# The last projection with positions on the partitions, and x transposed inside the delta rule

## The chip, the cores and the metric

The kernel runs on one core of a Trainium2 chip. The metric is the device time of one execution in microseconds. The kernel before took 3122.69 us (median of 3 runs, 3117.15 to 3126.64).

## The reference

Two layer blocks are computed on x, 1024 positions of 1024 features, in float32. The change is in the second block:

```python
def _layer(x, norm_gain, w_in, ..., w_up_a, w_up_b, w_out):
    xn = _rms(x, norm_gain)
    proj = einsum('bsd,dp->bsp', xn, w_in)
    ...                                          # conv, silu, l2 norms of q_a and k_a
    o_a = _gated_delta_rule(q_a, k_a, v_a, g, beta)   # 16 chunks of 64 positions, 4 heads
    y_a = (_rms(o_a, dn_out_gain) * silu(z_a)) @ w_up_a
    o_b = _stick_breaking(q_b, k_b, v_b) * silu(z_b)
    y_b = o_b @ w_up_b
    merged = gates[..., :1024] * y_a + gates[..., 1024:] * y_b
    return x + merged @ w_out                    # the last projection
```

## The kernel before

x stands in SBUF as `c.x` with features on the partitions ([128, 8 tiles of features, 1024 positions]), and so does everything that is multiplied. A float32 product is made of three products in the 32-bit round format: rounded activations by rounded weights, the activations' rest by rounded weights, rounded activations by the weights' rest. `Weights` (from L97) loads a weight tile of [1024 rows, 128 columns] into a slot of `w_raw`, GpSimd makes `w_hi` (L160) and `w_lo` (L163) from it, and TensorE multiplies it (L279): the weights are the stationary operand, 512 positions stream, and each tile of 128 output features takes 48 products (8 row blocks, 3 terms, 2 halves of the positions) into two PSUM banks in turn.

Stages are blocks of code, and all engines meet at a block's end. At the end of the second layer there are three. `merge` makes the gated sum `merged`, 8 tiles of features, rounded into `h_hi` and with its rest in `h_lo`. VectorE takes each tile from four PSUM banks (L2176, L2178, L2182), banks 0 to 3 and 4 to 7 in turn. TensorE starts the first tile of the last projection in the same block (`multiply_early`), in banks 0 and 1. `add_product` makes the other 7 tiles and adds each onto `c.x` (L526). `finish` transposes `c.x` on TensorE with the identity (L556, 8 transposes of 128x128 for 128 positions), ScalarE copies them out of PSUM (L565), and SyncE stores 512 KB for each of 8 position tiles (L571); its two buffers and the order of the steps set its pace.

The delta rule is one block in software-pipelined turns j (`TURNS` = 4, each of 256 positions, or four chunks of 64). Each engine's instructions are written out by hand in the order that they are issued, and the lists `DELTA_PE`, `DELTA_DVE` and so on number them for the semaphores. In turn j an inverse is built in five levels: x products (L3695), a mask on VectorE (L3960), the transpose of t (L3709) in bank 2 with its copy by ScalarE (L3865), t products (L3703), an addition on VectorE (L3968). Beside it the state of turn j-1 ("tail") is carried through its four chunks: products with the state (L3733, L3740), ScalarE's copies (`take_rest` L3872, `take_new` L3877, `take_out` L3885), the new state on VectorE (L3974). Turn -1 only prepares turn 0: scores of the keys (L3677), ScalarE's exponential of `dn_a` (L3925), GpSimd's and VectorE's products that give `dn_ab`. In each turn the exponential for the next turn stands between levels 2 and 3 in ScalarE's queue. It needs VectorE's L3952 on `dn_a`, which needs GpSimd's L3646, which needs the four loads of `dn_a` (L2935).

All loads and stores here are SyncE's, in its program order. The output `dn_o` has two buffers r; `take_out` of a chunk with b = 0 waits until the store of that buffer from the turn before has landed. In turn j SyncE asks for both stores of turn j-2 (L3560) after the loads of q and v.

## Time and profile before

| what | value |
|---|---|
| runs | 3117.15, 3122.69, 3126.64 us |
| profiled execution | 3120.36 us, of which the span of the trace is 3118.6 us |
| TensorE busy | 2951.2 us, 95% of the span |
| GpSimd, VectorE, ScalarE busy | 1042.4, 1536.0, 766.0 us |
| mean granted TensorE clock | 0.982 of full speed |
| delta rule's block | about 2403.5 to 2558.5 us from the span's start |
| merge's last tile and the last projection | 3011.2 to 3099.2 us |
| finish | 3100.8 us to the end of the span |

Engines are named PE (TensorE's matmuls), PEld (its weight loads), DVE (VectorE), ACT (ScalarE), POOL (GpSimd), SPq (SyncE's queue, where a row's duration is that of the issue). The times of one profiled execution are absolute positions on the span; busy time is averaged over stages that have different limits, so the 95% says little about the two places above, where TensorE waits.

### The profile page before, as it was taken

The numbers are of one execution on the slowest core, as the hardware profiler recorded it, in microseconds if no ns is written. First come the engines' busy times: TensorE is split into PE (matmuls) and PEld (weight loads), VectorE is DVE, ScalarE is ACT, GpSimd is POOL, SyncE is SP. The second block draws the span as 40 slices with busy tenths as digits, with TensorE's granted clock in tenths as the row PEclk, the third lists the DMA queues.
The fourth block names the chain that finished last, engine by engine and source line by source line (L and its number), as shares of the span: only waits on it lengthen the run. The fifth ranks groups of instructions, "written<-read, shape, count | busy, mean of one in ns | idle before, by whom it ended". The sixth has DMA issues, their size and how long they took to land. (4 is left out here: it accounts for less than half of the span.)

```text
span 3118.6 us, 48840 instructions
## 1 busy us (share of the span) xinstructions
PE 2951.2 (95%) x20526; PEld 2341.4 (75%) x20526; DVE 1536.0 (49%) x1539; ACT 766.0 (25%) x1098; POOL 1042.4 (33%) x531
## 2 busy tenths in 40 slices
PE   7998888999999989999999999999998899978898
PEld 6776777778878757788888888777886778855687
DVE  6554443333475253741615245777677323378640
ACT  5432222320011032100100001333323323256301
POOL 1331113344344412444444444311212444300242
PEclk9999999999999999999999999999999899999999
DMA  6243432442141101111111111122234334321231
GB/s 211 72 135 113 98 88 73 132 124 68 49 127 54 54 27 41 47 47 47 47 47 47 47 47 47 34 84 73 81 105 126 104 92 129 109 73 42 80 103 73
DMA packets 326263, 249.66 MB, mean 80 GB/s; under 512 B 46050, under 2 KB 293017, under 8 KB 326090
## 3 DMA queue, kind: packets, MB, share of 16 engines
q1 hardware_dynamic: 325834, 247.08, 26.7%
q8 instruction: 133, 2.18, 0.3%
q14 instruction: 40, 0.33, 0.0%
q10 hardware_dynamic: 256, 0.07, 0.0%
HBM read 187.86 MB, written 59.12 MB: 79 GB/s over the span
## 5 line engine op out<-in xcount | busy, mean ns | idle before, releaser
L160 POOL TENSOR_TENSOR w_hi<-w_raw,ones 128x1024 fp32r<-128x1024 f32 x170 | 412.1, 2424 | 1308.3 <-PE ps L279 823.8
L279 PE MATMUL ps<-h_hi,w_hi 128*128 128x512 f32 x2224 | 709.1, 400 | 6.8 <-POOL w_lo L176 3.7
L279 PE MATMUL ps<-h_lo,w_hi 128*128 128x512 f32 x2224 | 686.5, 390 | 0.0
L279 PE MATMUL ps<-h_hi,w_lo 128*128 128x512 f32 x2224 | 686.4, 390 | 0.0
L279 PEld LDWEIGHTS ps<-h_hi,w_hi 128*128 128x128 f32 x2224 | 416.0, 188 | 124.2 <-issue 36.9
L279 PEld LDWEIGHTS ps<-h_lo,w_hi 128*128 128x128 f32 x2224 | 418.1, 188 | 88.4
L279 PEld LDWEIGHTS ps<-h_hi,w_lo 128*128 128x128 f32 x2224 | 418.0, 188 | 88.2
L163 POOL TENSOR_TENSOR w_lo<-w_raw,w_hi 128x1024 fp32r<-128x1024 f32 x170 | 445.5, 2621 | 13.3
L653 ACT CAST hid_hi<-w_raw 128x512 f32 (+1 forms) x64 | 39.7, 621 | 574.1 <-DVE w_raw L681 574.1
L176 POOL TENSOR_TENSOR w_lo<-w_raw,w_hi 128x1024 fp32r<-128x1024 f32 x30 | 73.1, 2438 | 305.1 <-ACT w_hi L171 305.1
L279 PE MATMUL ps<-branch_hi,w_hi 128*128 128x512 f32 x512 | 162.3, 398 | 6.0 <-POOL w_lo L163 2.2
L279 PE MATMUL ps<-hid_hi,w_lo 128*128 128x512 f32 x512 | 161.6, 397 | 0.0
L279 PE MATMUL ps<-branch_lo,w_hi 128*128 128x512 f32 x512 | 161.2, 396 | 0.0
L279 PE MATMUL ps<-hid_lo,w_hi 128*128 128x512 f32 x512 | 161.2, 396 | 0.0
L279 PE MATMUL ps<-branch_hi,w_lo 128*128 128x512 f32 x512 | 160.2, 394 | 0.0
L279 PE MATMUL ps<-hid_hi,w_hi 128*128 128x512 f32 x512 | 159.9, 393 | 0.0
L681 DVE SCALAR_TENSOR_TENSOR w_raw<-w_raw 128x512 f32<-128x512 f32 x64 | 142.3, 2262 | 0.0
L697 DVE TENSOR_TENSOR x_t<-x_t,ps 128x1024 f32 (+1 forms) x24 | 29.3, 1221 | 221.1 <-PE ps L279 221.1
L3377 DVE RECIPROCAL p_root<-p_root 128x1024 f32<-128x1024 f32 x16 | 104.8, 6547 | 36.3 <-ACT p_root L3231 36.1
L279 PEld LDWEIGHTS ps<-branch_hi,w_hi 128*128 128x128 f32 x512 | 95.4, 188 | 31.8 <-issue 7.6
L279 PEld LDWEIGHTS ps<-hid_hi,w_hi 128*128 128x128 f32 x512 | 96.1, 188 | 23.9
L279 PEld LDWEIGHTS ps<-branch_hi,w_lo 128*128 128x128 f32 x512 | 96.1, 188 | 23.8
(449 smaller groups left out, 3902.3 us busy)
## 6 DMA issues: line engine op xcount, KB each, us to landing
w_raw<-in_w_in_dram SPq DMA_DIRECT2D x91, 512.0 KB, 5.0
w_raw<-in_w_up_dram SPq DMA_DIRECT2D x32, 512.0 KB, 4.1
w_raw<-in_w_down_dram SPq DMA_DIRECT2D x32, 512.0 KB, 4.1
kv_raw<-in_w_kv_dram SPq DMA_DIRECT2D x16, 512.0 KB, 5.0
mix_gates<-mix_sig SPq DMA_DIRECT2D x16, 512.0 KB, 3.0
mix_gate_b<-mix_gates SPq DMA_DIRECT2D x32, 256.0 KB, 4.1
mix_gates<-w_raw SPq DMA_DIRECT2D x16, 512.0 KB, 2.8
x_in<-in_x_dram SPq DMA_DIRECT2D x8, 512.0 KB, 9.1
```

What stands on the lines that cost most here:

```text
L160: pool.tensor_tensor(c.w_hi[:, s], c.w_raw[:, s], c.ones[:].unsqueeze(1).broadcast_to([P, KT, P]), ALU.mult).then_inc(c.w_rounded, 1)
L163: pool.tensor_tensor(c.w_lo[:, s], c.w_raw[:, s], c.w_hi[:, s].bitcast(F32), ALU.subtract).then_inc(c.w_split, 1)
L176: eng.tensor_tensor(c.w_lo[:, s], c.w_raw[:, s], c.w_hi[:, s].bitcast(F32), ALU.subtract).then_inc(c.w_split, 1)
L279: last = pe.matmul(o, w[:, s, k], a[:, k - offset, (half + h) * width:(half + h + 1) * width], start=(k == kts[0] and w is c.w_hi and a is ...
L653: act.copy(hid_hi[:, k, h * HALF:(h + 1) * HALF].rearrange("p a n -> p (a n)"), relu[:, h]).then_inc(rounded, 1)
L681: dve.scalar_tensor_tensor(out=relu[:, h], in0=relu[:, h], scalar=0.0, in1=relu[:, h], op0=ALU.max, op1=ALU.mult).then_inc(squared, 1)
L697: dve.tensor_tensor(rows, rows, c.ps[:, 4 + 2 * u:6 + 2 * u, :].rearrange("p b n -> p (b n)"), ALU.add).then_inc(down_free[u], 1)
L3377: v.mark(dve.reciprocal(root[:], root[:]))
```

## The change

`finish` goes away. In the last projection the roles of the operands are swapped: 128x128 tiles of `h_hi` and `h_lo` are stationary, and 512 columns of a weight row block stream, so that positions are on the output's partitions. The projection runs in two halves of the output columns. Half 0 goes over the row blocks k outside and the 8 position tiles t inside, all 8 PSUM banks open; half 1 goes over t outside and k inside, with the same split weights, which now all stay in SBUF. Weights are loaded as row blocks of [128, 1024] and split by GpSimd one after the other. VectorE adds each finished bank to a tile of x that was loaded from DRAM, already transposed, and SyncE stores it. Row blocks 0 and 1 are multiplied in merge's block; the second four banks are first waited for.

x is transposed in the delta rule's block: 16 groups of four transposes (`turn_x`), each copied by ScalarE (`take_x`) and stored to DRAM (`store_x`, 256 KB). Groups 0 to 6 stand in turn -1, behind the scores on TensorE and behind the exponential on ScalarE; groups 7 to 15 stand one to a level in turns 0, 1 and (one) 2, behind the t products, in bank 2, and TensorE waits for ScalarE's copy before the next transpose of t (`x_kept`). Before turn 0's first products TensorE waits for group 6. A copy waits until the store six groups before it has landed.

The delta rule's output stores are asked for earlier: buffer 0 of turn j-1 in turn j, after the load of `dn_left`, and buffer 1 of turn j-2 ahead of the loads of q and v. The first loads of the next stage's weights stand behind all x stores.

```diff
@@ finish() is removed, and this class is added @@
+class LastProjection:
+    def __init__(self, c, w, merged):
+        self.c, self.w, self.merged = c, w, merged
...
+        self.out = [at(c, 49152 + 2048 * t, f"last_out{t}", [P, HALF]) for t in range(TILES)]
...
+    def fetch(self, sp, k):
+        wait(sp, self.split, k - 1)
+        sp.dma_start(self.raw[k % 2], self.w[k * P:(k + 1) * P, :]).then_inc(self.loaded[k % 2], 16)
+    def load_first(self, sp):
+        for k in range(4):
+            self.fetch(sp, k)
+    def split_row(self, pool, k):
+        pool.wait_ge(self.loaded[k % 2], 16 * (k // 2 + 1))
+        pool.tensor_tensor(self.hi[k], self.raw[k % 2], c.ones[:, 0:1].broadcast_to([P, D]), ALU.mult).then_inc(self.rounded, 1)
+        pool.wait_ge(self.rounded, k + 1)
+        pool.tensor_tensor(self.lo[k], self.raw[k % 2], self.hi[k].bitcast(F32), ALU.subtract).then_inc(self.split, 1)
+    def split_some(self, pool, n):
+        c, end = self.c, self.merged.t0 + self.merged.total
+        for k in range(n):
+            pool.wait_ge(c.tile_done, end - n + k + 1)
+            self.split_row(pool, k)
+        self.split_row(pool, n)
+    def products(self, pe, half, k, t):
+        cut = slice(half * HALF, (half + 1) * HALF)
+        for a, w in ((c.h_hi, self.hi), (c.h_lo, self.hi), (c.h_hi, self.lo)):
+            last = pe.matmul(c.ps[:, t], a[:, k, t * P:(t + 1) * P], w[k][:, cut], start=k == 0 and a is c.h_hi and w is self.hi,
+                             stop=k == KT - 1 and w is self.lo, skip_group_check=True)
+    def multiply_early(self, pe, parts, hi, lo, before, banks):
+        for k in range(2):
+            before(k)
+            pe.wait_ge(self.split, k + 1)
+            for t in range(TILES):
+                if k == 0 and t == TILES // 2:
+                    banks(True)
+                self.products(pe, 0, k, t)
+    def run(self, out):
+        with c.nc.Block() as block:
+            @block.sync
+            def _(sp):
+                def part(src, half, t):
+                    return src[t * P:(t + 1) * P, half * HALF:(half + 1) * HALF]
+                def load_x(half, t):
+                    wait(sp, self.stored[t], 16 * half)
+                    sp.dma_start(self.out[t][:], part(c.scratch["x_turned"], half, t)).then_inc(self.x_in[t], 16)
+                def store(half, t):
+                    sp.wait_ge(self.taken, half * TILES + t + 1)
+                    sp.dma_start(part(out[0], half, t), self.out[t][:]).then_inc(self.stored[t], 16)
+                for k in range(4, KT):
+                    self.fetch(sp, k)
+                    for t in (2 * k - 8, 2 * k - 7):
+                        load_x(0, t)
+                for t in range(TILES):
+                    store(0, t)
+                for t in range(TILES):
+                    load_x(1, t)
+                for t in range(TILES):
+                    store(1, t)
+            @block.gpsimd
+            def _(pool):
+                for k in range(3, KT):
+                    self.split_row(pool, k)
+            @block.tensor
+            def _(pe):
+                for k in range(2, KT):
+                    pe.wait_ge(self.split, k + 1)
+                    for t in range(TILES):
+                        last = self.products(pe, 0, k, t)
+                        if k == KT - 1:
+                            last.then_inc(self.done, 1)
+                for t in range(TILES):
+                    pe.wait_ge(self.taken, t + 1)
+                    for k in range(KT):
+                        last = self.products(pe, 1, k, t)
+                    last.then_inc(self.done, 1)
+            @block.vector
+            def _(dve):
+                for n in range(2 * TILES):
+                    t = n % TILES
+                    dve.wait_ge(self.done, n + 1)
+                    dve.wait_ge(self.x_in[t], 16 * (n // TILES + 1))
+                    dve.tensor_tensor(self.out[t][:], self.out[t][:], c.ps[:, t], ALU.add).then_inc(self.taken, 1)
@@ in merge(), the tensor engine after its last tile @@
-                for h in range(2):
-                    pe.wait_ge(scaled[h], 2 * KT - 2)
-                following.multiply_early(pe, [([c.ps[:, 0], c.ps[:, 1]], range(KT))], c.h_hi, c.h_lo, before)
+                def banks(last):
+                    for h in range(2):
+                        pe.wait_ge(scaled[h], 2 * KT if last else 2 * KT - 2)
+                banks(False)
+                following.multiply_early(pe, [([c.ps[:, 0], c.ps[:, 1]], range(KT))], c.h_hi, c.h_lo, before, banks)
@@ in delta_rule() @@
+X_FIRST, X_SLOTS = 7, 6
+    x_bank = [0, 1, 3, 4, 5, 7, 2] + [2] * (2 * TILES - X_FIRST)
+    def x_between(j, level, body):
+        n = X_FIRST + 4 * j + level
+        if n < 2 * TILES:
+            body(n)
...
+            def store_x(n):
+                t, half = divmod(n, 2)
+                sp.wait_ge(x_taken, n + 1)
+                sp.dma_start(turned_x[t * P:(t + 1) * P, half * HALF:(half + 1) * HALF], x_tile[n % X_SLOTS]).then_inc(
+                    x_stored[n % X_SLOTS], 16)
+
             inputs.load(sp, "k", 1)
+            for n in range(X_FIRST):
+                store_x(n)
             for j in range(TURNS):
...
                 if j >= 2:
                     product(sp, "s3", j - 2)
+                    store(j - 2, 1)
                     inputs.load(sp, "q", j)
                     inputs.load(sp, "v", j)
-                    for r in range(2):
-                        store(j - 2, r)
                 if j + 1 < TURNS:
                     fill(sp, "kd1", j)
                     inputs.load_left(sp, j + 1)
+                if j:
+                    store(j - 1, 0)
+                if j + 1 < TURNS:
                     mask(sp, "qk", j)
                     inputs.load_h(sp, j + 1)
+                for level in range(4):
+                    x_between(j, level, store_x)
+            for q in range(X_SLOTS):
+                sp.wait_ge(x_stored[q], 16 * len(range(q, 2 * TILES, X_SLOTS)))
             following.load_first(sp)
-            for j in range(TURNS - 2, TURNS):
-                for r in range(2):
-                    store(j, r)
+            store(TURNS - 2, 1)
+            for r in range(2):
+                store(TURNS - 1, r)
...
+            def turn_x(n):
+                t, half = divmod(n, 2)
+                for k in range(4):
+                    last = pe.transpose(ps[:, x_bank[n], k * P:(k + 1) * P], c.x[:, 4 * half + k, t * P:(t + 1) * P], c.ident[:])
+                last.then_inc(x_turned, 1)
+
+            def x_kept(n):
+                pe.wait_ge(x_taken, n + 1)
...
                     mask(pe, "ab", j)
+                    if j == 0:
+                        x_kept(X_FIRST - 1)
                     x_products(j)
...
                     mask(pe, "xm1", j)
                     t_products(j)
+                    x_between(j, 0, turn_x)
...
                     mask(pe, "t1", j)
                     x_products(j)
+                    x_between(j, 0, x_kept)
                     turn_t(j, 2)
...
+                if turn < 0:
+                    for n in range(X_FIRST):
+                        turn_x(n)
...
+            def take_x(n):
+                act.wait_ge(x_turned, n + 1)
+                wait(act, x_stored[n % X_SLOTS], 16 * (n // X_SLOTS))
+                act.copy(x_tile[n % X_SLOTS], ps[:, x_bank[n]]).then_inc(x_taken, 1)
...
                     act.activation(up_a, up_a, ACT.Exp).then_inc(copied, 1)
+                if turn < 0:
+                    for n in range(X_FIRST):
+                        take_x(n)
                 if now:
+                    x_between(j, 2, take_x)
                     product(act, "tr3", j)
                     turned(j, 2)
                     take_k(j, 1)
@@ in second_block() @@
-    out_weights = residual_weights(c, d["w_out_2"][0])
-    merge_2(out_weights)
-    add_product(c, "out_2", out_weights, (c.h_hi, c.h_lo))
-    finish(c, out)
+    last = LastProjection(c, d["w_out_2"][0], merge_weights)
+    merge_2(last)
+    last.run(out)
```
TensorE in turn -1 and the first three levels of turn 0, before (ident is the identity, dn_t, dn_ab and dn_x the inverse's operands):

```order
L3677 MATMUL ps<-dn_k_14284 64x64 x16
L3695 MATMUL ps<-dn_t_16988,dn_ab 64x64 x16
L3709 MATMUL ps<-ident,dn_t_16988 128x128 x4
L3703 MATMUL ps<-dn_x,dn_tt_16996 64x64 x16
L3695 MATMUL ps<-dn_t_16988,dn_ab 64x64 x16
L3709 MATMUL ps<-ident,dn_t_16988 128x128 x4
L3703 MATMUL ps<-dn_x,dn_tt_16996 64x64 x16
```

and now, in the same place:

```order
L3789 MATMUL ps<-dn_k_14284 64x64 x16
L3796 MATMUL ps<-ident,x_t 128x128 x28
L3816 MATMUL ps<-dn_t_16988,dn_ab 64x64 x16
L3830 MATMUL ps<-ident,dn_t_16988 128x128 x4
L3824 MATMUL ps<-dn_x,dn_tt_16996 64x64 x16
L3796 MATMUL ps<-ident,x_t 128x128 x4
L3816 MATMUL ps<-dn_t_16988,dn_ab 64x64 x16
L3830 MATMUL ps<-ident,dn_t_16988 128x128 x4
L3824 MATMUL ps<-dn_x,dn_tt_16996 64x64 x16
L3796 MATMUL ps<-ident,x_t 128x128 x4
```

28 transposes of x stand between the scores and turn 0, and four more behind the t products of each level.

SyncE from the load of `dn_left` in turn 1 to the one in turn 2, before (second_oa is the output in DRAM):

```order
L2922 DMA dn_left<-second_left 128x4x256
L2928 DMA dn_up_h<-second_beta_decay 64x2x256 x2
L2935 DMA dn_a<-second_beta_decay 64x8x64 x4
L2918 DMA dn_grown<-second_grown 128x4x256
L2954 DMA dn_k_14292<-second_k 128x4x256
L2954 DMA dn_q_14285<-second_q 128x4x256
L2954 DMA dn_v_14286<-second_v 128x4x256
L3560 DMA second_oa<-dn_o 128x4x128 x2
L2922 DMA dn_left<-second_left 128x4x256
```

and now:

```order
L3008 DMA dn_left<-second_left 128x4x256
L3658 DMA second_oa<-dn_o 128x4x128
L3014 DMA dn_up_h<-second_beta_decay 64x2x256 x2
L3663 DMA x_turned<-w_raw 128x512 x4
L3021 DMA dn_a<-second_beta_decay 64x8x64 x4
L3004 DMA dn_grown<-second_grown 128x4x256
L3040 DMA dn_k_14292<-second_k 128x4x256
L3658 DMA second_oa<-dn_o 128x4x128
L3040 DMA dn_q_14285<-second_q 128x4x256
L3040 DMA dn_v_14286<-second_v 128x4x256
L3008 DMA dn_left<-second_left 128x4x256
```

The store of buffer 0 has moved ahead of the loads of dn_up_h, dn_a, dn_grown, dn_k, dn_q and dn_v, the store of buffer 1 ahead of those of dn_q and dn_v, and four stores of x stand between.

TensorE at the end of the program, before:

```order
L279 MATMUL ps<-h_hi,w_hi 128x512 x2
L279 MATMUL ps<-h_lo,w_hi 128x512 x2
L279 MATMUL ps<-h_hi,w_lo 128x512 x2
L70 REGISTER_ALU
L70 COMPARE_AND_BRANCH
L479 UNCONDITIONAL_BRANCH
L551 UNCONDITIONAL_BRANCH
L556 MATMUL ps<-ident,x_t 128x128 x64
```

and now (last_w7h and last_w7l are the split row block 7):

```order
L588 MATMUL ps<-last_w6h,h_hi 128x512
L588 MATMUL ps<-last_w6h,h_lo 128x512
L588 MATMUL ps<-last_w6l,h_hi 128x512
L588 MATMUL ps<-last_w7h,h_hi 128x512
L588 MATMUL ps<-last_w7h,h_lo 128x512
L588 MATMUL ps<-last_w7l,h_hi 128x512
L603 UNCONDITIONAL_BRANCH
```

No transpose is left at the end; the products of one (k, t) go to one bank, three in succession, where before two banks took turns.

## Rows read from the trace of the kernel before

**Rows 1.** The page's span; the last chain in order of time (start, us, what).

```profile
span 3118.6 us, 48840 instructions
...
3111.75 2.66 DMA out_dram<-out_tok
...
3114.49 1.01 ACT out_tok L565
```

**Rows 2.** Timeline, end of the last projection (start, us, what, count, idle before).

```profile
3098.59 0.61 PE L279 MATMUL ps<-h_hi,w_lo 128*128 128x512 f32 x2
3099.24 1.22 DVE L526 TENSOR_TENSOR x_t<-x_t,ps 128x1024 f32<-128x1024 f32 x1 [9.66 <-PE ps L279]
```

**Rows 3.** Timeline, TensorE and VectorE around merge's last tile.

```profile
3011.15 0.70 PE L279 MATMUL ps<-h_hi,w_hi 128*128 128x512 f32 x2
...
3022.76 0.70 PE L279 MATMUL ps<-h_hi,w_hi 128*128 128x512 f32 x2 [0.47 <-PEq L2094]
...
3014.85 0.68 DVE L2176 TENSOR_TENSOR mix_gate_b<-mix_gate_b,ps 128x512 f32<-128x512 f32 x1
```

**Rows 4.** Timeline, GpSimd in the same stretch.

```profile
3011.39 2.39 POOL L160 TENSOR_TENSOR w_hi<-w_raw,ones 128x1024 fp32r<-128x1024 f32 x1 [0.45 <-PE ps L279]
3013.86 2.74 POOL L163 TENSOR_TENSOR w_lo<-w_raw,w_hi 128x1024 fp32r<-128x1024 f32 x1
```

**Rows 5.** Loads of the last projection's weights, microseconds from issue to landing.

```profile
DMA to landing us min/median/max: 3.3/4.2/7.5
```

**Rows 6.** Timeline, TensorE, products of 512 columns into one bank in pairs.

```profile
1124.74 3.60 PE L2778 MATMUL ps<-xa_prob_t,xa_v 128*128 128x512 f32 x8
```

**Rows 7.** Timeline, the delta rule's first microseconds.

```profile
2403.54 1.72 PE L3677 MATMUL ps<-dn_k 128*64 128x64 f32 x32 [3.89 <-PEq L3033]
...
2407.05 0.63 ACT L3925 ACTIVATE dn_a<-dn_a 128x512 f32<-128x512 f32 x1 [1.93 <-DVE dn_a L3952]
...
2410.30 2.64 SPq L2935 DMA_DIRECT2D dn_a<-second_beta_decay  x4
...
2410.32 1.13 PE L3695 MATMUL ps<-dn_t,dn_ab 64*64 64x64 f32 x32 [5.07 <-DVE dn_ab L4023]
...
2412.53 0.58 ACT L3865 COPY dn_tt<-ps 128x512 f32<-128x512 f32 x1 [4.86 <-PE ps L3709]
```

**Rows 8.** Windows: busy us of PE, PEld, DVE, ACT, POOL, PEclk, DMA share, GB/s.

```profile
3104.00:3108.00 4.00, 2.06 (x17) 1.58 (x16) 0.00 (x0) 2.02 (x2) 0.00 (x0) 1.00 0.72 286
20.00:25.00 5.00, 4.07 (x18) 3.70 (x18) 2.72 (x5) 3.72 (x10) 0.00 (x0) 0.52 0.36 140
25.00:30.00 5.00, 0.63 (x2) 0.56 (x3) 4.80 (x8) 4.98 (x7) 0.00 (x0) 0.82 0.01 2
...
2409.00:2427.00 18.00, 13.50 (x248) 11.17 (x248) 6.12 (x13) 4.08 (x7) 8.33 (x9) 0.50 0.47 120
```

**Rows 9.** Timeline, GpSimd waiting for the loads of dn_a.

```profile
2420.11 1.04 POOL L3646 TENSOR_TENSOR dn_a<-dn_a,decay_col 128x512 f32<-128x512 f32 x1 [6.48 <-DMA dn_a<-second_beta_decay]
```

**Rows 10.** Timeline, turn 1, level 3.

```profile
2450.29 0.63 ACT L3925 ACTIVATE dn_a<-dn_a 128x512 f32<-128x512 f32 x1 [0.34 <-DVE dn_a L3952]
...
2450.34 0.66 PE L3709 MATMUL ps<-ident,dn_t 128*128 128x128 f32 x4
```

**Rows 11.** Timeline, turn 2: TensorE, then ScalarE and SyncE; turn 3 the same place.

```profile
2481.25 1.97 PE L3740 MATMUL ps<-dn_q,dn_state 128*128 128x64 f32 x8 [4.27 <-ACT dn_o L3885]
...
2485.91 0.66 PE L3709 MATMUL ps<-ident,dn_t 128*128 128x128 f32 x4
...
2511.47 1.10 PE L3740 MATMUL ps<-dn_q,dn_state 128*128 128x64 f32 x8
...
2514.43 0.66 PE L3709 MATMUL ps<-ident,dn_t 128*128 128x128 f32 x4
...
2480.82 0.37 ACT L3885 COPY dn_o<-ps 128x256 f32<-128x256 f32 x1 [4.25 <-DMA second_oa<-dn_o]
...
DMA to landing us min/median/max: 2.3/4.6/9.4
```

57 lines of the change are left out of this document (29 added, 28 removed).

## The prediction

> **What bounds the kernel now.** I read the page's busy table first (TensorE 95% of the span), then the last chain in order of time, then the timelines of the two stretches in which TensorE does not have its work in a row: the program's end and the delta rule.
>
> At the end, the last product ends at 3098.59 + 0.61 = 3099.20 [rows 2] and the span at 3118.6 [rows 1]: 19.4 us in which TensorE has 64 transposes. The chain there repeats one step: a copy of 1.01 us, a store that lands 2.66 us after it, the next copy. The last copy ends at 3115.50; with the landing that is 3118.16, so 0.4 us lie between the last landing and the end.
>
> In the delta rule's turn 2, ScalarE's copy of `dn_o` waits 4.25 us for a store of that buffer, and TensorE 4.27 us for the copy [rows 11]. Afterwards the clock is low: the four groups from L3740 to the next L3709 take 2485.91 - 2481.25 = 4.66 us, against 2514.43 - 2511.47 = 2.96 us in turn 3.
>
> At the block's start TensorE scores for 1.72 us, then idles 5.07 us until turn 0 at 2410.32 [rows 7], and the granted clock is 0.50 of full speed over 2409 to 2427 [rows 8], which is 1.2 GHz against 2.4: nearly the whole of turn 0.
>
> **The end of the program.** The number and the shape of the products stay: 384 of 512 columns. The last 336 now take 3099.20 - 3022.76 = 76.4 us [rows 2, 3], 0.227 us each, with no gap; I keep that pace. After the last product there now come VectorE's addition of 512 columns out of PSUM (0.68 us, the nearest row is L2176 [rows 3]), a store of 256 KB, and the end. Stores of this size landed in 2.3 to 9.4 us [rows 11], those of twice the size in an otherwise empty queue in 2.66 [rows 1]; the last store has the queue to itself, so I take 2.5. Sum 0.1 + 0.7 + 2.5 + 0.4 = 3.7 us for 19.4: **-15.7**.
>
> Against it, row block 0 goes over all eight banks. Merge's last tile is in banks 4 to 7. TensorE starts at 3011.15, has 12 products in banks 0 to 3 (2.7 us, to 3013.9), and then waits for VectorE's last take, which ends at 3014.85 + 0.68 = 3015.5 [rows 3]: **+1.7**. The barrier's 0.47 us stays (before it stood at 3022.76); the one ahead of `finish` is within the 19.4.
>
> Next is whether the weights come in time. GpSimd needs 3013.86 + 2.74 - 3011.39 = 5.2 us for a row block while VectorE is busy beside it [rows 4], and TensorE 24 x 0.227 = 5.45. Row block 1 starts when merge's last tile is done, as tile 1 did, and is split at 3016.6, when TensorE, in need of it at 3015.5 + 2.7 = 3018.3, is not yet there. Block 2 is split by 3021.8, needed at about 3024.3. Block 3 is held back by the block's barrier: GpSimd starts it at about 3024 and ends at 3029.2, TensorE needs it at 3029.8. So there is no wait, with 0.6 us to spare, growing by 0.3 for each row block. The load of block k is asked for when block k-2 is split, one row block (5.2 us) ahead. Loads of the same 512 KB land in 3.3 to 7.5 us, in the middle 4.2 [rows 5], under 5.2. At the upper end the pace is 7.5 for four row blocks, at most 4 x 2.05 = 8 us. I take the middle, **0**.
>
> Three products in succession now accumulate in one bank. No row has that in this format. Bounds: nothing, or a product's whole 0.39 us (0.61 us for two that start 0.227 apart [rows 2]) where 0.227 counts now, 0.16 x 384 = 62 us. The nearest row has 8 passes of 512 columns that accumulate in pairs in one bank: 3.60 us for 8 [rows 6], 0.45 each, no more than two passes of this kind at 0.227. I take **0**.
>
> Together **-14.0**.
>
> **The delta rule, turn -1 and turn 0.** 28 transposes follow the scores on TensorE, in what was idle time. At the low clock 16 of them kept TensorE busy most of the 4.07 us in 20 to 25 us [rows 8], about 0.23 each; at the full clock four take 0.66 us [rows 10]. ScalarE copies groups behind the exponential, which ends at 2407.68 [rows 7], 0.58 us each and about half a microsecond apart. Group 6 also needs group 0's store to have landed: copied at 2408.3, issued, and 2.5 us later, 2411.1; its own copy ends at 2411.7. Turn 0 starts there and not at 2410.32: **+1.4**. Nothing else was near this wait before.
>
> TensorE is then busy from 2403.54 to past 2410. In turn 2 the full clock was back 4.7 us after the work had resumed without a gap [rows 11], so I expect it by 2409, and turn 0 at full clock. A level takes 4.60 us in turn 0 before (three levels from 2410.32 at half clock); with the x products, the transpose and the t products each 0.44 us shorter it takes 3.3. The four transposes of a level stand where TensorE waits for VectorE's addition (0.5 us) and cost nothing there; `x_kept` is met just when the next transpose would start. Three levels give back 3 x 1.3 = 3.9.
>
> Then `dn_a` is late. Its loads were issued at 2410.30 [rows 7] and landed at 2420.11 [rows 9]. They now stand behind seven stores, to be issued from about 2412.2 on, with up to 1.8 MB ahead of them: landing about 2422.2, GpSimd's 1.04 us, VectorE's 0.7, the exponential 0.63, group 9's copy 0.58 (it stands behind the exponential), and only then the transpose of level 4, at 2425.2, with the fast levels ready for it at 2422.1. This takes back 3.1, and the fifth level, once past it, gains a bit over 1 against a turn that was then coming back to full clock. Start of turn 1 by this sum: 1.4 - 3.9 + 3.1 - 1.0 = **-0.4**. Bounds: -2.5 with the loads in time, +4.6 with the clock still low (below).
>
> **Turns 1 and 2.** TensorE is nearly always busy there, so four groups in turn 1 cost 4 x 0.53 = 2.1, and group 15 in turn 2 costs 0.5. In level 3 of turn 1 the exponential ran from 2450.29 to 2450.92 while the transpose of t began at 2450.34 [rows 10]; with the copy of group 13 behind it the transpose starts at 2451.5, of which 0.5 is the group's own time: +0.7. So **+2.8** in turn 1 (bounds +0.5, if gaps of about 1.8 us in that turn take them up, and +4).
>
> The wait in turn 2 goes. Buffer 0's store is asked for when chunk 1's output is copied, some 24 us ahead of the copy that needs it; even 9.4 us to landing is in time. What is late next there is VectorE's new state, with which the copy ends as TensorE arrives. -4.3 for the wait, -1.7 for the clock, +0.5 for group 15: **-5.5**. The next stage's weights are loaded some 13 us later, but GpSimd splits them only near 2530: hidden; without that cover it would be about 5 us.
>
> The delta rule: -0.4 + 2.8 - 5.5 = **-3.1**.
>
> **Sum.** 3120.36 - 14.0 - 3.1 = 3103.3 for the profiled execution, which is 2.3 under the median. I forecast **3104**.
>
> **Rivals.**
> 1. *The half clock stays through turn 0.* For it: 18 us at 0.50 with TensorE 75% busy [rows 8]. Against it: transposes alone, 2.06 of 4 us, kept 1.00 near the end, and at the start the clock rose after a run of transposes (0.52 in 20 to 25, 0.82 in 25 to 30) [rows 8]. Price: the transposes' last group later by 0.6, each level 0.4 longer (0.9 us of transposes for 0.5 of addition), 0.7 at the exponential, no gain of 1.3 a level: turn 1 starts at +4.6. Time 3120.4 - 14.0 + 4.6 + 2.8 - 5.5 = **3108**.
> The Trainium skill, TensorE: Matmul & The Clock Gate, PE-mode transpose, says that the full clock does not engage for transposes, since they do not count as busy in the same way. By that rule this rival holds. The rows just named speak against it for holding the clock and, less sharply, for raising it.
> 2. *The stores' order does not free the copy*, because the store waits in a queue that x's stores now fill. Against it: the 24 us. Price 6.0: **3109**.
> 3. *The row blocks come late* (loads at 7.5 us): **3111**.
> 4. *Slower than before.* The three products in one bank do not overlap. At the whole price, 62 us, the time is **3166**; it decides from 17.1 / 384 = 0.045 us a product. Against it: rows 6.
> 5. *Turn 0 and 1 cost more* (stores of x hold up `dn_a` or a copy by 3 to 4 us): **3107**.
>
> **How the numbers follow.** Forecast 0.60, rival 1 0.14, rival 2 0.05, rival 3 0.09, rival 4 0.04, rival 5 0.08. No change is within 0.3% (9.4 us) of the median, the least that a measurement here tells apart: above 3113.3 it is no gain. Faster needs only that most of the 14 us comes: 0.87. Same 0.09 (rival 3 with another one, or a small rival 4), slower 0.04. Range: below, turn 0 with its loads in time (-2), turn 1's gaps (-2), some execution scatter: 3096. Above, rivals 1 to 3 and 5: 3112.
>
> **What would show it.** The span's end about 3.7 us after the last product, with no transpose there; a wait of 1.7 us on TensorE after the first 12 products of the last projection and none for GpSimd after it, 0.227 us a product; clock 1.00 in turn 0 and a ScalarE or VectorE wait for `dn_a` in it; no ScalarE wait for `second_oa`; turn 2 near 29 us. Wrong would be products further apart than 0.23 us, clock 0.50 after the 28 transposes, or waits for the split of row blocks 3 to 7.

## The result, and the profile after

The kernel after takes 3112.47 us (median of 10 runs, 3105.20 to 3119.45), the kernel before 3122.88 us beside it (10 runs). The ratio is 0.9969 with a 95% interval of 0.9961 to 0.9978, so 10 us less, 7 to 12. The forecast was 3104 with a range up to 3112: the direction was right, and 8 us of the expected 19 (from the median) did not come. The profiled execution of after took 3119.45 us, the longest of its ten. So its span, 3117.6 us, hardly differs from the 3118.6 of before, and one trace alone says too little. A second one, of the same kernel, follows with the experiments.

First the chain that ended last in after, read in order of time (start, us, what).

```profile
3035.80 78.61 PE ps L588 x336
...
3114.43 0.69 DVE last_out L656
```

The span ends at 3117.6. The last product ends where VectorE's addition begins, about 3114.41, and 3.2 us remain, where there were 19.4 [rows 1, 2]. The 336 products before it take 78.61 us, where the same number took 76.4 [rows 2, 3].

Next the timeline around the hand-over from the merge (start, us, engine, line, what, count, idle before).

```profile
3027.08 0.47 PE L588 MATMUL ps<-w_hi,h_hi 128*128 128x512 f32 x1 [1.12 <-DVE mix_gate_b L2262]
...
3034.43 0.39 PE L588 MATMUL ps<-w_lo,h_hi 128*128 128x512 f32 x1
...
3034.66 0.39 PE L588 MATMUL ps<-w_hi,h_hi 128*128 128x512 f32 x1
...
3035.80 0.48 PE L588 MATMUL ps<-last_w2h,h_hi 128*128 128x512 f32 x1 [0.30 <-PEq L2177]
...
3036.34 0.39 PE L588 MATMUL ps<-last_w2l,h_hi 128*128 128x512 f32 x1
...
3036.58 0.40 PE L588 MATMUL ps<-last_w2h,h_hi 128*128 128x512 f32 x1
```

TensorE waits 1.12 us at its thirteenth product for VectorE's take of the merge's last bank, and 0.30 at the block's barrier; nothing here waits for GpSimd. The starts tell the pace: 0.23 apart while the moving operand is `w_hi` or `w_lo` (rows 0 and 1 of the weights), 0.24 with `last_w2l` and `last_w2h`. Over longer stretches of the same timeline it is 0.2267 and 0.2333.

Now the start of the delta rule: TensorE, ScalarE, SyncE's queue, GpSimd.

```profile
2406.92 1.67 PE L3789 MATMUL ps<-dn_k 128*64 128x64 f32 x32 [3.90 <-PEq L3119]
...
2408.52 4.34 PE L3796 MATMUL ps<-ident,x_t 128*128 128x128 f32 x28
...
2415.87 0.69 PE L3816 MATMUL ps<-dn_t,dn_ab 64*64 64x64 f32 x32 [3.01 <-ACT w_raw L4001]
...
2429.98 0.66 PE L3830 MATMUL ps<-ident,dn_t 128*128 128x128 f32 x4 [2.01 <-ACT w_raw L4001]
...
2431.31 1.13 PE L3824 MATMUL ps<-dn_x,dn_tt 64*64 64x64 f32 x32 [0.24 <-ACT dn_tt L4004]
...
2410.99 3.00 ACT L4001 COPY w_raw<-ps 128x512 f32<-128x512 f32 x6
...
2415.14 0.58 ACT L4001 COPY w_raw<-ps 128x512 f32<-128x512 f32 x1 [1.14 <-DMA x_turned<-w_raw]
...
2411.59 4.48 SPq L3663 DMA_DIRECT2D x_turned<-w_raw  x7
...
2416.11 2.67 SPq L3021 DMA_DIRECT2D dn_a<-second_beta_decay  x4
...
2425.94 1.04 POOL L3758 TENSOR_TENSOR dn_a<-dn_a,decay_col 128x512 f32<-128x512 f32 x1 [8.88 <-DMA dn_a<-second_beta_decay]
```

28 transposes stand where TensorE idled [rows 7]. Then it waits 3.01 us for the seventh copy, and that copy waits 1.14 us for a store. SyncE spends 4.48 us issuing seven stores, and only then asks for `dn_a`; GpSimd waits 8.88 us for it (6.48 before [rows 9]). TensorE feels it as 2.01 us at 2429.98.

The granted clock of the same stretch, and of turn 1 (busy us of PE, PEld, DVE, ACT, POOL, then PEclk, DMA share, GB/s).

```profile
2409.00:2411.00 2.00, 2.00 (x12) 2.00 (x12) 2.00 (x2) 0.54 (x2) 0.87 (x1) 0.56 1.00 374
...
2411.00:2412.80 1.80, 1.80 (x18) 1.62 (x15) 0.77 (x2) 1.80 (x5) 1.63 (x1) 1.00 0.89 308
...
2417.80:2421.00 3.20, 3.18 (x69) 2.61 (x69) 1.09 (x3) 0.58 (x1) 0.00 (x0) 0.50 0.17 44
...
2448.00:2452.00 4.00, 0.73 (x6) 0.37 (x5) 0.28 (x2) 0.58 (x1) 0.00 (x0) 0.96 1.04 223
...
2452.00:2456.00 4.00, 3.91 (x55) 3.35 (x55) 0.87 (x2) 0.00 (x0) 1.55 (x2) 0.50 0.22 67
```

From 2408.52 to 2412.86 TensorE has nothing but transposes, and over 2411 to 2412.8 it stands at 1.00, which is 2.4 GHz. After the 3.01 us of idle time it is back at 0.50 over 2417.8 to 2421, and once more behind the 2.01 us of idle time: the 32 t products at 2431.31 take 1.13 us, where they take 0.69 at full clock. So parts of three of turn 0's five levels are at half clock, where nearly all of turn 0 was [rows 8]. The Trainium skill, TensorE: Matmul & The Clock Gate, PE-mode transpose, says that the full clock does not engage for transposes; the trace differs, and decides.

Turn 1 and turn 2 of after: TensorE, one line of the DMA queues over 2444 to 2453, and ScalarE's copy of `dn_o`.

```profile
2439.84 0.69 PE L3816 MATMUL ps<-dn_t,dn_ab 64*64 64x64 f32 x32 [1.82 <-DVE dn_ab L4169]
...
2448.24 0.48 PE L3878 MATMUL ps<-dn_v_new,dn_k_nat 64*128 64x128 f32 x3
...
2452.09 0.80 PE L3878 MATMUL ps<-dn_v_new,dn_k_nat 64*128 64x128 f32 x5 [3.36 <-issue]
...
q8 instruction: 1, 0.02, 1.1%
...
2476.58 0.69 PE L3816 MATMUL ps<-dn_t,dn_ab 64*64 64x64 f32 x32
...
2505.69 0.52 PE L3816 MATMUL ps<-dn_t,dn_ab 64*64 64x64 f32 x20
...
2489.29 0.38 ACT L4024 COPY dn_o<-ps 128x256 f32<-128x256 f32 x1
```

Turn 1 goes from 2439.84 to 2476.58, 36.74 us. In the midst of eight products of one kind there are 3.36 us before which TensorE waited for nothing that the profile shows; one transfer of the instruction queue lies there, with the DMA share at 1.04, and the clock is at 0.50 behind it (2452 to 2456, above). Turn 2 takes 29.11 us, and ScalarE's copy of `dn_o` waits for no DMA (4.25 us before [rows 11]).

So that executions can be compared stage by stage, here are the lengths that the starts in each trace give (us). "Start" is from the delta block's first product to turn 0's first x product, turns 0 to 2 go from x product to x product, "block" from that first product to the first product of the next projection, "attention" from there to the last merge's first product, "merge" from there to the start of its last pair of products. Stops of TensorE and stretches at half clock are inside these lengths.

| kernel | start | turn 0 | turn 1 | turn 2 | block | attention | merge |
|---|---|---|---|---|---|---|---|
| before | 6.78 | 23.62 | 30.32 | 34.65 | 143.9 | 373.5 | 89.8 |
| before, again | 6.79 | 23.63 | 30.32 | 33.90 | 143.3 | 374.3 | 89.8 |
| stores only | 6.78 | 23.61 | 30.33 | 30.07 | 139.3 | 374.1 | 90.8 |
| end only | 6.79 | 24.05 | 28.76 | 33.58 | 141.7 | 377.0 | 89.8 |
| end and stores | 6.78 | 23.58 | 29.95 | 29.53 | 138.3 | 375.8 | 89.8 |
| after | 8.95 | 23.97 | 36.74 | 29.11 | 147.3 | 377.3 | 91.1 |
| after, again | 10.00 | 23.50 | 31.40 | 29.11 | 142.5 | 375.2 | 91.5 |
| all tiles moved by 32 bytes | 9.16 | 23.36 | 31.36 | 29.11 | 141.5 | 376.2 | 91.3 |
| last tiles moved by 416 | 8.45 | 24.16 | 30.26 | 29.55 | 140.9 | 376.7 | 91.4 |
| x not stored | 7.70 | 22.78 | 31.44 | 29.64 | 140.1 | 377.6 | 91.6 |
| early | 6.84 | 26.71 | 31.45 | 29.87 | 143.4 | 377.6 | 91.7 |
| before, same remainders | 6.77 | 23.61 | 30.47 | 33.84 | 143.6 | 374.0 | 87.8 |
| after, same remainders | 9.28 | 24.67 | 30.23 | 29.11 | 141.8 | 375.7 | 91.0 |
| best | 6.81 | 20.87 | 31.32 | 31.53 | 139.0 | 373.8 | 93.0 |
| after, 64 waits | 10.01 | 24.12 | 31.59 | 29.11 | 143.3 | 374.4 | 94.8 |
| best, 64 waits | 6.80 | 21.20 | 31.26 | 31.53 | 139.3 | 374.9 | 89.3 |

### The profile page after: what moved, and what is told of

Its sections match the earlier page's. It is cut to its first block and busy times, and to the rows that moved or that the text cites. A ratio compares the mean times of both kernels' runs of the same rounds, so it can differ in the third digit from the quotient of the medians.

```text
span 3117.6 us, 48836 instructions
## 1 busy us (share of the span) xinstructions
PE 2953.7 (95%) x20526; PEld 2340.9 (75%) x20526; DVE 1550.2 (50%) x1547; ACT 766.0 (25%) x1106; POOL 1039.9 (33%) x531
## 5 line engine op out<-in xcount | busy, mean ns | idle before, releaser
L160 POOL TENSOR_TENSOR w_hi<-w_raw,ones 128x1024 fp32r<-128x1024 f32 x162 | 391.6, 2417 | 1270.5 <-PE ps L279 797.7
L279 PE MATMUL ps<-h_hi,w_hi 128*128 128x512 f32 x2096 | 669.8, 401 | 7.2 <-POOL w_lo L176 3.7
L279 PE MATMUL ps<-h_lo,w_hi 128*128 128x512 f32 x2096 | 647.0, 390 | 0.0
L279 PE MATMUL ps<-h_hi,w_lo 128*128 128x512 f32 x2096 | 646.9, 390 | 0.0
L279 PEld LDWEIGHTS ps<-h_hi,w_hi 128*128 128x128 f32 x2096 | 392.2, 188 | 119.0 <-issue 35.8
L279 PEld LDWEIGHTS ps<-h_lo,w_hi 128*128 128x128 f32 x2096 | 394.2, 188 | 83.5
L279 PEld LDWEIGHTS ps<-h_hi,w_lo 128*128 128x128 f32 x2096 | 394.0, 188 | 82.9
L163 POOL TENSOR_TENSOR w_lo<-w_raw,w_hi 128x1024 fp32r<-128x1024 f32 x162 | 426.4, 2632 | 12.7
L176 POOL TENSOR_TENSOR w_lo<-w_raw,w_hi 128x1024 fp32r<-128x1024 f32 x30 | 74.1, 2471 | 306.4 <-ACT w_hi L171 306.4
```

The lines of the kernel that those rows point to most:

```text
L160: pool.tensor_tensor(c.w_hi[:, s], c.w_raw[:, s], c.ones[:].unsqueeze(1).broadcast_to([P, KT, P]), ALU.mult).then_inc(c.w_rounded, 1)
L163: pool.tensor_tensor(c.w_lo[:, s], c.w_raw[:, s], c.w_hi[:, s].bitcast(F32), ALU.subtract).then_inc(c.w_split, 1)
L176: eng.tensor_tensor(c.w_lo[:, s], c.w_raw[:, s], c.w_hi[:, s].bitcast(F32), ALU.subtract).then_inc(c.w_split, 1)
L279: last = pe.matmul(o, w[:, s, k], a[:, k - offset, (half + h) * width:(half + h + 1) * width], start=(k == kts[0] and w is c.w_hi and a is ...
```

## The experiments

**The end alone.** The function `delta_rule` is that of before. The turning of x and its stores are left out, and the values for the last addition come from the kernel's input, so what is added is not the x of this layer.

```diff
-                    sp.dma_start(self.out[t][:], part(c.scratch["x_turned"], half, t)).then_inc(self.x_in[t], 16)
+                    sp.dma_start(self.out[t][:], part(self.x_from, half, t)).then_inc(self.x_in[t], 16)
+    last.x_from = d["x"][0]
```

> The kernel after with the delta rule of before: the last projection stays with positions on partitions, but x is turned nowhere and the values added at the end are those of the input x as it lies in DRAM, so the part left out is the turning of x and its stores. Theory A (the end is worth its -16.2 us at the tail, less 1.1 us at the hand-over from the merge and 2.2 us of slower products in the last block; the rest of the difference lies in the delta rule's block and in the scatter between executions): 3122.9 - 12.9 = 3110, between 3108 and 3112. Rival B (the 5.1 us that the profiled execution after lost between the delta rule and the merge come with the changed end or its stores, not with scatter): 3115 or more. Rival C (the products of the last block are as slow as before's and nothing is lost there): 3107 or less.

Measured: 3110.66 us (ratio 0.9960, 0.9946 to 0.9974), 13 us less than before, as theory A has it; the interval reaches from 8 to 17 and does not shut out rival C by the time (nor B, at its very edge). Its last block shuts it out: 336 products in 78.60 us.

**The stores alone.** Before, with the new order of requests in SyncE's queue.

```diff
+                    store(j - 2, 1)
                     inputs.load(sp, "q", j)
                     inputs.load(sp, "v", j)
-                    for r in range(2):
-                        store(j - 2, r)
                 if j + 1 < TURNS:
                     fill(sp, "kd1", j)
                     inputs.load_left(sp, j + 1)
+                if j:
+                    store(j - 1, 0)
```

> The kernel before with one part of the change: the delta rule's stores of dn_o asked for ahead of the next turn's loads; nothing is turned, the projection is the old one. Theory A (turn 2's wait of 4.3 us on the store and the low clock behind it, 1.7 us, go; nothing else moves): 3122.9 - 5.5 to 6 = 3117. Rival B (the wait goes but another takes its place, as the loads stand 0.6 us later in the queue): 3120 to 3123. In the trace, A has no idle time of ScalarE put down to the DMA second_oa in turn 2, B has a wait of PE for a load or a copy of about the same length there.

Measured: 3115.95 us (ratio 0.9980, 0.9971 to 0.9990), 8 us less by the medians, 3 to 9 by the interval. Turn 2 by its first and the next turn's first x product, and ScalarE's copy in it:

```profile
2463.24 0.69 PE L3697 MATMUL ps<-dn_t,dn_ab 64*64 64x64 f32 x32
...
2493.31 0.69 PE L3697 MATMUL ps<-dn_t,dn_ab 64*64 64x64 f32 x32
...
2475.36 0.38 ACT L3887 COPY dn_o<-ps 128x256 f32<-128x256 f32 x1
```

30.07 us for 34.65, with no wait for a DMA ahead of the copy. Theory A.

**x turned but not stored.** The stores of x are left out, ScalarE waits for its own earlier copy instead of the store, and the last block adds the kernel's input.

```diff
-            for n in range(X_FIRST):
-                store_x(n)
...
-                for level in range(4):
-                    x_between(j, level, store_x)
...
-                wait(act, x_stored[n % X_SLOTS], 16 * (n // X_SLOTS))
+                wait(act, x_taken, n + 1 - X_SLOTS)
```

> The kernel after with the turned x never stored: the transposes and ScalarE's copies of x stay, the 16 stores to DRAM and ScalarE's waits for them are left out, and the last block adds the input x as it lies in DRAM. Theory A (the stores' traffic makes the two losses that the trace of after shows over the forecast: the loads of dn_a and what stands behind them in SyncE's queue come late, and PE stands 3.4 us in turn 1 with nothing to wait for while the DMA share is over 1.0, after which its clock is at the lower level for 7 us): 3112.5 - 6 to 8 = 3105 to 3107, and turn 1 takes about 31 us instead of 36.7. Rival B (PE's stop in turn 1 has nothing to do with the stores, but with the longer program or chance): at most the 1.1 us of the seventh copy's wait goes, 3111 to 3113, and turn 1 still shows the stop in this or another place.

Measured: 3110.28 us (ratio 0.9960, 0.9946 to 0.9974), 2 us under after, which is less than the interval. By the table the start is 1.3 to 2.3 us shorter than in the two traces of after and turn 0 about 1, and turn 1 takes 31.44 us. That is what A said of turn 1, but the second trace of after shows that turn 1 has this length with all the stores too. So A holds for the start and falls for turn 1; and there is a stop of 2.30 us on TensorE, before which it waited for nothing shown, in turn 0 of this kernel too, without any store of x. With that stop left aside turn 0 would be 20.5 us, 3 us less than with the stores: the idle time behind the 28 transposes is shorter, and the clock stays at 1.00 over 2410 to 2426. By the traces, then, the stores of x cost about 5 us up to turn 1; by the medians it is 2, and the two intervals overlap.

**All tiles placed by hand moved by 32 bytes.**

```diff
-    return c.nc.alloc_sbuf_tensor_at(name, shape, dt, offset=(c.aux_base + 31) // 32 * 32 + off)
+    return c.nc.alloc_sbuf_tensor_at(name, shape, dt, offset=(c.aux_base + 63) // 64 * 64 + off)
```

> The kernel after with the base of every tile placed by hand behind the fixed ones moved up by 32 bytes, from 157408 (32 over a multiple of 64) to 157440 (a multiple of 64); nothing else differs. Theory A (a product whose moving operand starts 32 bytes off a multiple of 64 takes 0.2333 us instead of 0.2268): the last block's 288 products with the weights as moving operand from there go at 0.227, 1.9 us less; so do the 1536 products that move branch tiles in the merges and the 1536 that move hid tiles, if those lie there, 20 us less: 3112.5 - 12 to 22 = 3090 to 3100. Rival B (the pace depends on which operand stands still or on the part of SBUF, not on the alignment): no change, 3112, and the products still take 0.2333 us.

Measured: 3108.17 us (ratio 0.9957, 0.9941 to 0.9974), and in its chain:

```profile
3022.14 78.24 PE ps L588 x336
```

78.24 us for 78.61. The hid tiles' products still went at 0.2333. Theory A of alignment to 64 bytes falls. Rival B is not confirmed either, since something moved a little.

**After once more, unchanged.**

> The kernel after, unchanged, for a second profiled execution. The first one took 3119.45 us, 7 us over the median of its kernel. Theory A (PE's stop of 3.4 us in turn 1, with the low clock behind it, is an accident of single executions: the trace of the run with moved tiles, whose delta rule is the same code, has turn 1 at 31.4 us without it): turn 1 takes about 31 us, the block from its first product to the next projection about 141.5 us instead of 147.3, and the profiled span is 3106 to 3112. Theory B (it belongs to the kernel): turn 1 takes 36 to 37 us again.

Measured: 3111.23 us (6 runs; ratio 0.9968, 0.9956 to 0.9979), the same gain a second time. Turn 0's first products, those of its second level, turn 1's first, the eight products that had the stop in their midst, turn 2's first, and the last block:

```profile
2414.93 0.69 PE L3816 MATMUL ps<-dn_t,dn_ab 64*64 64x64 f32 x32 [4.05 <-ACT w_raw L4001]
...
2419.42 1.13 PE L3816 MATMUL ps<-dn_t,dn_ab 64*64 64x64 f32 x32
...
2438.43 0.69 PE L3816 MATMUL ps<-dn_t,dn_ab 64*64 64x64 f32 x32 [1.82 <-DVE dn_ab L4169]
...
2448.00 0.72 PE L3878 MATMUL ps<-dn_v_new,dn_k_nat 64*128 64x128 f32 x8
...
2469.83 0.69 PE L3816 MATMUL ps<-dn_t,dn_ab 64*64 64x64 f32 x32
...
3027.36 78.61 PE ps L588 x336
```

The eight products L3878 stand in one row and turn 1 takes 31.40 us. Theory A: the stop of 3.36 us belongs to an execution, not to the kernel. The wait for the seventh copy is there again, and longer (4.05 us), and the half clock behind it too: the x products of the second level take 1.13 us, and the clock is 0.50 over 2416 to 2425, so in three of turn 0's five levels.

**Before once more, unchanged.**

> The kernel before, unchanged, for a second profiled execution. From the projection behind the delta rule to the merge's first product the four profiled kernels with the new end took 376.2 to 377.6 us, the two with the old end 373.5 and 374.1, although no instruction there differs. Theory A (chance, by where the clock falls in the attention's transposes): this execution lies anywhere between 373 and 378. Theory B (it belongs to the kernels with the new end): 373 to 374.5 again.

Measured: 3123.26 us, attention 374.3 us. With "stores only" and the realigned before, four kernels with the old end lie at 373.5 to 374.3, the kernels with the new one at 373.8 to 377.6. They overlap by now, so the two theories are not told apart. The middle of the second group is 1 to 2 us higher, and its cause stays open.

**The last projection's tiles moved by 416 bytes.**

```diff
-                side.append(at(c, 8192 * (k - 2) + 4096 * n, f"last_w{k}{'hl'[n]}", [P, D], F32R)[:])
-        self.out = [at(c, 49152 + 2048 * t, f"last_out{t}", [P, HALF]) for t in range(TILES)]
+                side.append(at(c, 416 + 8192 * (k - 2) + 4096 * n, f"last_w{k}{'hl'[n]}", [P, D], F32R)[:])
+        self.out = [at(c, 49152 + 416 + 2048 * t, f"last_out{t}", [P, HALF]) for t in range(TILES)]
```

> The kernel after with the last projection's tiles behind the fixed ones (the split rows 2 to 7 and the eight output tiles) moved up by 416 bytes, so that they start 128 bytes over a multiple of 2048, as the tiles h_hi, h_lo, w_hi and w_lo do. Theory A (the products are slow, 0.2333 us instead of 0.2268, where moving and stationary operand start at different remainders of 2048): the 336 products of the last block take 76.3 us instead of 78.6. Theory B (they are slow because the moving operand lies in that part of SBUF, or because it is the stationary operand that changes with every product): 78.6 us again.

Measured: 3107.88 us in one run. The chain's row, and the first and last product of a stretch of TensorE's timeline that has 45 from the one to the other:

```profile
3026.39 76.46 PE ps L588 x336
...
3039.65 0.39 PE L588 MATMUL ps<-last_w4h,h_lo 128*128 128x512 f32 x1
...
3049.85 0.39 PE L588 MATMUL ps<-last_w6h,h_lo 128*128 128x512 f32 x1
```

76.46 us, and 10.20 / 45 = 0.2267 a product. Theory A: the same code, the same data, the same order; only where the moving operand begins has changed. Its tile now begins at the remainder of 2048 at which the tile of the stationary one begins.

**Early.** Six groups ahead of turn 0 instead of seven, `dn_a` asked for ahead of x's stores, turn 0's products behind two copies; the last tiles as in the run before.

```diff
-X_FIRST, X_SLOTS = 7, 6
+X_FIRST, X_SLOTS = 6, 6
...
-            for n in range(X_FIRST):
-                store_x(n)
...
                     inputs.load_a(sp, j + 1)
+                if j == 0:
+                    for n in range(X_FIRST):
+                        store_x(n)
...
-                        x_kept(X_FIRST - 1)
+                        x_kept(1)
```

> The kernel after with the same moved tiles, and with x's turning arranged otherwise ahead of turn 0: six groups of transposes instead of seven (the seventh no longer waits for the first one's store, the others follow one place earlier in the turns), turn 0's first products wait for two copies instead of seven, two of ScalarE's copies follow behind its first copy of turn 0, and SyncE asks for dn_a of turn 1 ahead of x's stores. Theory A (the first products of turn 0 came 2.2 us late for the seventh copy and its store, and dn_a's lateness cost 2 us at the start of turn 1): from the block's first product to turn 0's first products 6.8 to 7.3 us instead of 9.0, turn 0 22.5 to 23.5 us, and the whole 3 to 5 us faster than after: 3107 to 3110; by 2 us less again if the moved tiles quicken the last block. Theory B (the clock takes it back: with PE idle at another time it is at the lower level in another stretch): the same as after within 2 us, 3110 to 3114.

Measured: 3110.76 us (ratio 0.9963, 0.9949 to 0.9977), the same as after within its interval. Three rows of TensorE and one of ScalarE:

```profile
2410.75 0.69 PE L3817 MATMUL ps<-dn_t,dn_ab 64*64 64x64 f32 x32 [1.35 <-DVE dn_ab L4173]
...
2419.70 1.11 PE L3831 MATMUL ps<-ident,dn_t 128*128 128x128 f32 x4 [5.00 <-ACT w_raw L4002]
...
2437.46 0.69 PE L3817 MATMUL ps<-dn_t,dn_ab 64*64 64x64 f32 x32 [1.82 <-DVE dn_ab L4173]
...
2419.06 0.59 ACT L4002 COPY w_raw<-ps 128x512 f32<-128x512 f32 x1 [5.43 <-DMA x_turned<-w_raw]
```

The start is as short as expected (6.84 us), but turn 0 takes 26.71 us. The seventh group now needs slot 0 in turn 0's first level, and the store of it landed late, as it stands behind the four loads of `dn_a`: 5.43 us on ScalarE, 5.00 on TensorE. Neither theory had that wait; the gain went there.

**End and stores, x turned nowhere.** The first two experiments together.

> The kernel after with x turned nowhere (the last block adds the input x as it lies in DRAM, the part left out being the turning of x and its stores), but with the delta rule's stores of dn_o asked for early as in after: both parts of the change that were to gain, without the part that pays. Theory A (turning x costs what the traces show of it: from the delta block's first product to the next projection 139.3 us without it in the run with the early stores alone, 140.9, 141.5 and 142.5 with it, so 1.6 to 3.2 us): 3112 - 2.5 = 3109 to 3110. Theory B (the medians of the single parts add up, -13 for the end and -7.6 for the stores, and turning x costs the 10 us that are then missing): 3102 to 3104. The stretch from the first product to the next projection is 139.3 us under both.

Measured: 3105.07 us (ratio 0.9946, 0.9930 to 0.9963), 15.6 us under the before measured beside it. That lies between the theories. From the block column (the first trace of after, with its stop, left aside), turning x in this arrangement costs 140.9 to 143.3 less 138.3, so 2.6 to 5.0 us, and in the merge column another 1.3 to 1.9.

**Both operands at the same remainder, in the whole kernel.** Five small fixed tiles and a pad go ahead of `h_hi`.

```diff
+    c.vec = sb("vec", [P, 2 * P])
+    c.eps = sb("eps", [P, 6])
+    c.both_gains = sb("both_gains", [P, KT])
+    c.lmid = sb("lmid", [P, CT, CHUNKS + 1])
+    c.lend = sb("lend", [P, CT, CHUNKS])
+    c.pad = sb("pad", [P, 8])
     c.h_base = (nc.sbuf_base + 31) // 32 * 32
```

> The kernel after with five small fixed tiles and 32 spare bytes placed ahead of h_hi instead of behind w_lo, nothing else: h_hi, h_lo, w_hi, w_lo and the base of all tiles placed by hand then start at the same remainder of 2048. Theory A (what moving the last tiles by 416 bytes did to the 336 products of the last block, 0.2340 to 0.2275 us for one, holds for every product of 128 by 512 with one operand from there): the 1536 products that move branch tiles in the merges and the 1536 that move hid tiles go at 0.227 instead of 0.2333, 20 us less, and the last block 2.2 us less: 3111.5 - 22 = 3089, between 3086 and 3094. Theory B (the merges and the block of hid tiles are bound by VectorE's or GpSimd's work per tile as soon as TensorE is 3% faster): a half or less of the 20 us, 3097 to 3105, with PE's idle time put down to DVE or POOL in those blocks.

Measured: 3086.17 us (ratio 0.9893, 0.9877 to 0.9910), 25 us under after. A stretch of the merge in after, with 44 products from the first row's start to the last's, and one of this kernel, with 45, and this one's last block:

```profile
2999.72 0.63 PE L279 MATMUL ps<-branch_lo,w_hi 128*128 128x512 f32 x2
...
3009.99 0.39 PE L279 MATMUL ps<-branch_hi,w_lo 128*128 128x512 f32 x1
```

```profile
2949.74 0.39 PE L279 MATMUL ps<-branch_hi,w_lo 128*128 128x512 f32 x1
...
2959.93 0.39 PE L279 MATMUL ps<-branch_lo,w_hi 128*128 128x512 f32 x1
...
3003.53 76.46 PE ps L589 x336
```

Before the edit 10.27 / 44 = 0.2334 us a product, with it 10.19 / 45 = 0.2264. Theory A. It also shuts out that the moving operand's own place decides: the tiles placed by hand begin at 157440 in this kernel (157408 and the 32 spare bytes), 1792 over a multiple of 2048, as in the run moved by 32 bytes, where their products took 0.232 to 0.2333 us. What differs between the two is where the stationary tiles begin, at 1792 here and at 128 there.

**Best.** The same, with the early arrangement, its seventh group only at the third level of turn 0.

```diff
-        n = X_FIRST + 4 * j + level
-        if n < 2 * TILES:
+        n = X_FIRST + 4 * j + level - 2
+        if X_FIRST <= n < 2 * TILES:
```

> The kernel of the run before in this call (same remainder of 2048 for both operands) with x's turning arranged as in the early kernel, but with the seventh group only at the third level of turn 0: there it waited 5.0 us at the first level for the store of the first, since SyncE had asked for dn_a ahead of it. Theory A (that wait goes as the store has landed by then, and turn 0 takes 23 to 24 us instead of 26.7; from the block's first product to turn 0's 6.8 us): 2 to 3 us faster than the kernel with the same remainders alone, 3084 to 3091. Theory B (two groups less in turn 0 leave PE idle there, its clock falls to the lower level as it did in before, and the four groups more in turn 2 cost 0.7 us each): no gain over it, or 1 to 2 us slower.

Measured: 3080.41 us (ratio 0.9866, 0.9850 to 0.9883), 40 us less than the before measured beside it and 31 less than after, and below theory A's 3084. Turn 0's first products and turn 1's first:

```profile
2386.74 0.69 PE L3818 MATMUL ps<-dn_t,dn_ab 64*64 64x64 f32 x32 [1.32 <-DVE dn_ab L4174]
...
2407.61 1.13 PE L3818 MATMUL ps<-dn_t,dn_ab 64*64 64x64 f32 x32 [1.81 <-DVE dn_ab L4174]
```

Turn 0's x products take 0.69 us (1.13 at half clock [rows 7]), and turn 0 is over in 20.87 us, better than theory A said and against B: the clock is at 1.00 over 2387 to 2407 without the two groups. Turn 2 pays 2.4 for its three more groups.

**Before with the same remainders.**

> The kernel before with the same five small tiles and 32 spare bytes ahead of h_hi, nothing of the change. Theory A (the remainders alone quicken the 3072 products that move branch and hid tiles, and nothing else; the old last projection moves h_hi and h_lo and was at 0.227 us already): 3121 - 20 to 22 = 3099 to 3101, and the change is then worth 13 to 15 us on these places instead of 10, since its last block no longer runs slower. Theory B (the products have little to do with it, and the 25 us that the kernel after gained came in part from other accesses): 3095 or less here too.

Measured: 3094.97 us (4 runs, 3092.77 to 3101.10; ratio 0.9914, 0.9897 to 0.9931). That is 25 us less by the medians, 22 to 32 by the interval: B's time, with A's 22 at the interval's end. The trace is A's: the profiled execution, the longest of the four, is 19 us under that of before, and it is the branch and hid products that have gone from 0.2333 us to 0.2267. Where the medians' other 3 to 5 us come from is open. The change is worth 9 us by the medians here, where A had 13 to 15, but the intervals of the two kernels overlap. In the merge column they are 87.8 and 91.0 us; 1.5 of these 3.2 us are seven products at half clock at the beginning of the second.

**64 waits more in SyncE's program.** In all kernels so far that turn x, and in none that does not, SyncE's first load of `mix_gates` in the merge is slow to issue. (Where x is not turned, a later load of `mix_gates` is, 27 us behind the merge's first product and with 1.1 to 1.4 us.) The second execution of after, with a line of VectorE's groups over the merge:

```profile
2935.49 2.25 SPq L2188 DMA_DIRECT2D w_raw<-mix_gates  x1
...
L2264 DVE TENSOR_TENSOR w_raw<-w_raw,mix_gate_b 128x512 f32<-128x512 f32 x8 | 9.1, 1134 | 0.3
```

and the end alone, the same two rows:

```profile
2939.42 0.44 SPq L2188 DMA_DIRECT2D w_raw<-mix_gates  x1
...
L2264 DVE TENSOR_TENSOR w_raw<-w_raw,mix_gate_b 128x512 f32<-128x512 f32 x8 | 6.1, 768 | 0.3
```

2.25 us against 0.44, and VectorE's product 1134 ns against 768; what makes that product longer is not shown. To test whether it is SyncE's own loading of instructions, its program was made longer ahead of it, in after and in best.

```diff
             following.load_first(sp)
+            for _ in range(64):
+                sp.wait_ge(x_stored[0], 16)
```

> The kernel after with 64 waits more in SyncE's program, at the end of the delta rule's block where it idles, for a semaphore that has long stood at the value. They do nothing but move what follows by 64 instructions. In the eight profiled kernels that turn x, SyncE's first load of mix_gates in the last merge takes 1.5 to 2.4 us to issue, with one transfer of the instruction queue beside it; in the six that turn no x it takes 0.44 us with no such transfer, and their merge is 1.4 to 1.8 us shorter. Theory A (it is the place of SyncE's next load of instructions that has moved into the merge, because its program has grown): this issue takes 0.44 us again, the 384 products of the merge take 89.8 us instead of 91.1 to 91.6, and the whole 1 to 2 us less than after, 3109 to 3111. Theory B (the place does not depend on the length ahead of it, or the merge is slower for another reason): 1.5 us or more for the issue, or 0.44 us for it and still 91 us for the merge.

> The fastest kernel so far (same remainders, x's turning rearranged) with the same 64 waits in SyncE's program. Its merge took 93.0 us, where the kernel before with the same remainders takes 87.8. Theory A (SyncE's stop in the merge is the cause, and costs more here because TensorE is 3% faster): the issue takes 0.44 us, the merge about 88 us, the whole 3 to 5 us less, 3075 to 3077. Theory B (chance in this execution, or VectorE's and GpSimd's work in another phase): the merge stays at 91 to 93 us, 3080.

Measured: 3112.35 us (ratio 0.9966, 0.9956 to 0.9977) and 3082.42 us (ratio 0.9872, 0.9855 to 0.9888), no change in either. SyncE in the two:

```profile
2935.38 1.81 SPq L2188 DMA_DIRECT2D w_raw<-mix_gates  x1
```

```profile
2911.98 1.16 SPq L2189 DMA_DIRECT2D mix_gate_b<-mix_gates  x1
```

In after the slow issue stays (1.81 us); in best it has moved on by one request and is 1.16 us, and the merge takes 89.3 us instead of 93.0. But 2.9 of these 3.7 us are the clock's, since the first 14 products of best's merge were at half clock (0.50 over 2893 to 2898) and those with the 64 waits were not (1.00 over 2899 to 2904). After's merge took 94.8 us with the 64 waits for the same reason, so the waits do not bring the clock up, and "stores only" 90.8, with five such products. Theory A falls as it was put: 64 instructions do not take the stop out of the merge. In the traces the transfer of queue q8 stays 13 to 16 us behind the merge's first product in both, 13 in after, and comes at 1 and 27 us in the kernels that turn no x, while a small transfer of q14, absent there in after, came in behind it, at 18 and 22 us. That would fit q8 feeding TensorE, whose program the 64 transposes made longer, but no run here moved TensorE's program alone. What is shown: the early place of the slow issue, the merge's 1.3 to 1.9 us (half clock left aside), and the turning of x come together. What joins them is open.

## Why the prediction was right or wrong, step by step

- *The tail, -15.7.* Right: 19.4 us became 3.2, so -16.2.
- *The banks, +1.7.* Right in place and kind; the wait is 1.12 us.
- *Weights in time, 0, and three products in one bank, 0.* Both right. TensorE waits for no split, and in the merge's block the three in succession go at 0.2267. The rival of 62 us is out.
- *"0.227 us each, with no gap; I keep that pace."* This step failed: 78.61 us for 336, +2.2. The products' number and shape had stayed, but the moving operand's place had not. The moved tiles gave 76.46. The trace of before had shown it: the merges' products, moving tiles from the same part of the memory, were at 0.2333 (44 of them from 2949.95 to 2960.22, 10.27 us), and I had read only the last projection's.
- *Group 6 and its store, +1.4.* Right mechanism, too small: +1.7 to +3.2 in six traces. The store was taken to land in 2.5 us; issued at 2411.59, it freed the copy at 2415.14, 3.5 us later, while six more stores followed it.
- *Turn 0 at full clock: -0.4 at the start of turn 1, so -1.8 in turn 0.* This step failed. Turn 0 takes 23.4 to 24.7 us, 23.6 before: nothing gained. The clock did rise during the transposes, as forecast, but it did not hold: it fell behind the idle time that follows them, which I had made 1.4 us too short. Of the 3.9 us that the first three levels were to give back, 2.8 came in the first trace (11.1 us for 13.9) and 0.6 in the second (13.3), where the half clock lasted longer. The lateness of `dn_a` was to take back 3.1: the fourth level took 3.2 us more in the first trace (8.1 for 4.9), with a wait of 2.01 and half clock behind it, and 0.4 more in the second, which came to it later. The fifth level was to gain 1.0 and gained nothing, 4.8 us in all three; before's had been at full clock already. Best has neither the long idle time nor the late `dn_a`, and two groups less, and its turn 0 takes 20.9.
- *Turn 1, +2.8.* By the lengths too much: 30.2 to 31.6 us for 30.3 in all but one execution, so 0 to 1.3. But before's 30.3 hold two stops of TensorE, 0.89 and 0.55 us, before which it waited for nothing shown, and its second trace's 1.17 and 0.28. Without such stops on either side it is 30.2 to 31.5 for 28.9, so +1.3 to +2.6, and the forecast was near. The profiled execution had +6.4 from its stop and the clock behind it.
- *Turn 2, -5.5.* Right: 29.11 us for 34.65 (33.58, 33.84 and 33.90 in the other three traces with the old order, so -4.5 to -4.8 by these).
- *The merge and the attention stage.* No term stood for them, as no instruction there changed. The merge cost 1.3 to 1.9 us more; attention 1 to 4 us more in the traces, which may be chance.

Together, with the middle of each: -16.2 + 1.1 + 2.2 + 2.4 + 0.1 + 0.8 - 5.2 + 1.5 = -13.3, and with the 2 us of attention -11, for the -10 measured. Of the rivals, the fifth (x's stores hold up a copy) came in part, and the first in part too, since the half clock returned, for parts of three of turn 0's five levels in both traces and not for the turn. Small losses, each under 3 us, ate nearly half of the gain, where I had put only whole rivals.

## What to carry to other kernels

When work is given other operands, look up the pace of products that read from the same place, not of those with the same shape: 3% on 3400 products was worth more here than the change itself, and five small tiles and a pad put elsewhere brought it. A store or load that is moved ahead of others delays them by its own transfer; follow the slot that it frees as well as the one that it fills, as two of the arrangements tried here lost their gain on the same slot. And with effects under 10 us take a second trace before a stage is blamed, since the longest stop of the first one was not there again.

## What was not expected of the hardware

- A product of 128 by 512 took 0.2267 us where the tiles of the moving and the stationary operand begin at the same remainder of 2048 bytes, and 0.2333 us where they were 1632 bytes apart in this measure. With 1664 it was 0.2333 for the hid tiles and 0.232 for the branch tiles and the last block. These are the beginnings of whole tiles. The 128 columns that a product takes as its stationary operand lie at every multiple of 512 bytes in such a tile (`w[:, s, k]`, `a[:, k, t * P:(t + 1) * P]`), and the pace is 0.2267 with all of them, so differences that are multiples of 512 do no harm; 1632 and 1664 are 96 and 128 over one. No smaller unit was tried. The one case that does not fit is the second half of the last block of after, where rows 0 and 1 of the weights, at the good remainder, were at 0.231 among slow ones.
- TensorE stopped for 0.2 to 3.4 us without anything to wait for inside the delta rule in most traces: 3.36 us in the first of after, not at all in the second. In the two that were looked up, before and after, a transfer of the instruction queue lay beside it; that it is the cause is not shown.
- The granted clock rose to 1.00 in the midst of 28 transposes, behind 1.67 us of scores, in the first trace of after (0.56 over 2409 to 2411, then 1.00) and in the second (0.55 over 2407 to 2409, then 1.00); in before, the scores and 5.07 us of idle time behind them, it was 0.50 over 2409 to 2427 [rows 7, 8].
